# The gather of the next block's rows behind all gate and up products, its turn behind the activation's transposes, in the expert stage of a decoder layer

## What was changed

The gather of block e + 1 stands in one piece behind all gate and up products of block e, and the turn behind the transposes of the activation, ahead of the wait for their copy. ScalarE and VectorE take their work in the matching order: silu and the product with up come before the copies of the gathered rows, and on ScalarE the copy of `aT` before the copy of the turned rows. `gather` is the function that the loop's first block already used. The two new entries of the table of shared semaphores are used by nothing in the functions shown.

```diff
--- before.py
+++ after.py
@@ -183,6 +183,8 @@
     "lg_read": ("scale2_one", 1),
     "xf_ready": ("q4_ready", 1),
     "rint_ready": ("msq_ready", 2),
+    "slots_ready": ("sel_ready", 3),
+    "x_first": ("sel_ready", 4),
 }
 
 
@@ -598,9 +600,9 @@
 
             def body(e):
 
-                rows_out(e + 1)
                 dve.wait_ge(S("sg_ready"), e + 1)
                 V.tensor_tensor(AC[hi, :], SG[hi, :], bank[hi, 2, :], ALU.mult).then_inc(S("act_ready"), 1)
+                rows_out(e + 1)
                 turned_out(e + 1)
                 select(e + 2)
                 dve.wait_ge(S("y_written"), Y_FILLED + 16 * e)
@@ -671,12 +673,12 @@
                 nc.scalar.copy(xT[:, 0, :, :], bank[:, 0, :].rearrange("p (k s) -> p k s", k=4)).then_inc(S("xg_ready"), 1)
 
             def body(e):
-                rows_out(e + 1)
                 act.wait_ge(used, len(plan) + e * RING + 8)
                 nc.scalar.activation(SG[hi, :], bank[0:64, 2, :], ACT.Silu).then_inc(S("sg_ready"), 1)
-                turned_out(e + 1)
+                rows_out(e + 1)
                 act.wait_ge(S("at_ps"), e + 1)
                 nc.scalar.copy(aT, bank[:, 3, 0:256].rearrange("p (j s) -> p j s", j=4)).then_inc(S("at_ready"), 1)
+                turned_out(e + 1)
                 act.wait_ge(used, len(plan) + (e + 1) * RING)
                 act.wait_ge(S("y_written"), Y_FILLED + 16 * e)
                 nc.scalar.copy(YS[:, 0, :], bank[:, 4, :]).then_inc(S("ys_act"), 1)
@@ -714,24 +716,6 @@
                                    start=False, stop=True)
                 mm.then_inc(S("ga_ps"), 1)
 
-            def gather_samples(it):
-
-                for q in range(4):
-                    r = slice(32 * q, 32 * q + 32)
-                    mm = pe.matmul(bank[64 * (q % 2):64 * (q % 2) + 64, q // 2, :], sel[r, 2, :], H[r, 2, 0:512],
-                                   start=False, stop=True)
-                mm.then_inc(S("ga_ps"), 1)
-
-            def gather_pair(it, i):
-
-                if i == 0:
-                    pe.wait_ge(S("sel_ready"), it + 1)
-                for b in range(2):
-                    for h in range(2):
-                        q = 2 * i + h
-                        pe.matmul(bank[64 * h:64 * h + 64, i, :], sel[:, b, :], H[:, b, 512 * q:512 * q + 512],
-                                  start=(b == 0), stop=False)
-
             def turn(it):
 
                 pe.wait_ge(S("rows_ready"), 2 * it + 2)
@@ -753,16 +737,13 @@
                                        ring[:, j, 512 * (k % 4):512 * (k % 4) + 512], start=(k == 0), stop=(k == KD - 1))
                         if k % 4 == 3:
                             mm.then_inc(used, 1)
-                    if k in (3, 7):
-                        gather_pair(e + 1, k // 4)
-                    elif k == 11:
-                        gather_samples(e + 1)
-                turn(e + 1)
+                gather(e + 1)
                 pe.wait_ge(S("rint_ready"), since("rint_ready") + 3)
                 pe.wait_ge(S("act_ready"), e + 1)
                 for j in range(4):
                     mm = pe.transpose(bank[:, 3, SLOTS * j:SLOTS * j + SLOTS], AC[hi, j:FE:4], ident[hi, 64:128])
                 mm.then_inc(S("at_ps"), 1)
+                turn(e + 1)
                 pe.wait_ge(S("at_ready"), e + 1)
                 pe.wait_ge(S("ys_act"), e + 1)
                 pe.wait_ge(S("ys_dve"), e + 1)
```

## The program it belongs to

```python
def _hier_moe(h, rg_w, rg_b, re_w, re_b, w_gate, w_up, w_down):
    ...
    comb = comb.reshape(T, N_EXPERTS).astype(h.dtype)
    hg = jnp.einsum('td,edf->tef', t, w_gate)
    hu = jnp.einsum('td,edf->tef', t, w_up)
    act = jax.nn.silu(hg) * hu * comb[:, :, None]
    out = jnp.einsum('tef,efd->td', act, w_down)
    return out.reshape(B, L, D)
```

## The kernel as it stood

| what | before |
|---|---|
| median time of three runs | 1746.58 us (1746.25 to 1747.17) |
| the profiled execution's own time, and its span | 1748.22 us, 1746.4 us |
| busy: TensorE, VectorE, ScalarE | 93%, 30%, 19% |
| granted clock, mean of the span | 0.967 |
| chain that ended last | TensorE 63%, DMA 31% (27% of it the up chunks) |
| start of the first block of the loop, start of the next ones | 698.3, 726.6, 754.7 us, then every 28.08 us until 1119.7 us, the sixteenth |
| DMA rate in the slices of 43.7 us that begin at 742, 786, 829, 873, 917 and 960 us | 259, 422, 422, 375, 307, 423 GB/s |
| DMA rate in the following slices up to 1659 us | 421 or 422 GB/s |
| copy of one gathered bank (128x512): VectorE, ScalarE | 692 ns, 586 ns |

### One profiled run, no edit

The page is one execution under the profiler, slowest core; times in us unless marked ns, Lnnn a source line. Parts: engine busy times, 40 slices in busy tenths (PEclk is TensorE's granted clock), DMA queues, the critical chain, the costliest instruction groups (busy, mean ns, idle before and its releaser), DMA issues.

```text
span 1746.4 us, 23478 instructions
## 1 busy us (share of the span) xinstructions
PE 1624.3 (93%) x8925; PEld 696.9 (40%) x8926; DVE 518.3 (30%) x1467; ACT 324.3 (19%) x601; POOL 145.2 (8%) x218
## 2 busy tenths in 40 slices
PE   4999999999998997999999999999999999999984
PEld 2557555464444444333333333333333333333321
DVE  6457334231333447421211212121211112121215
ACT  3110000132223321121111111121111111111111
POOL 5001000410300400100000000000000000000010
PEclk9899999999799996999999999999999999999996
DMA  9993887952478997969997999999999999999954
GB/s 301 386 369 126 309 289 283 294 151 96 160 273 348 342 375 313 346 259 422 422 375 307 423 421 422 421 422 421 422 421 422 421 421 421 422 421 421 421 238 154
DMA packets 124903, 597.44 MB, mean 342 GB/s; under 512 B 16665, under 2 KB 21561, under 8 KB 65929
## 3 DMA queue, kind: packets, MB, share of 16 engines
q1 hardware_dynamic: 105984, 547.95, 78.8%
q0 software_dynamic: 18384, 46.05, 7.8%
q10 hardware_dynamic: 482, 2.70, 0.5%
HBM read 565.78 MB, written 43.94 MB: 349 GB/s over the span
## 4 chain that ended last, share of the span: by engine, by line
PE 63%; DMA 31%; DVE 3%; ACT 2%; issue 1%; POOL 0%; SPq 0%; POOLq 0%; DVEq 0%; ACTq 0%
DMA ring<-in_exp_w_up 27%; PE bank L752 17%; PE bank L772 6%; PE bank L2325 6%; PE bank L2233 5%; PE bank L2082 4%; PE bank L732 3%; PE bank L338 3%; DMA ring<-in_ada_w 3%; PE bank L2276 2%; PE bank L2165 2%; PE bank L2060 2%; PE bank L833 1%; PE bank L721 1%; PE bank L2072 1%
## 5 line engine op out<-in xcount | busy, mean ns | idle before, releaser
L752 PE MATMUL bank<-ring,BC 128*64 128x512 f32 x2176 | 550.6, 595 | 13.8 <-DMA ring<-in_exp_w_up 12.2
L752 PEld LDWEIGHTS bank<-ring,BC 128*64 128x64 f32 x2176 | 172.9, 137 | 350.3 <-issue 292.0
L772 PE MATMUL bank<-ring,BC 128*64 128x512 f32 x1088 | 241.0, 595 | 15.7 <-ACT BC L679 15.7
L582 DVE COPY MOD<-bank 128x512 f32<-128x512 f32 x35 | 24.2, 692 | 497.0 <-PE bank L721 493.9
L732 PE MATMUL bank<-H,BC 128*64 128x512 f32 x544 | 158.7, 592 | 0.0
L772 PEld LDWEIGHTS bank<-ring,BC 128*64 128x64 f32 x1088 | 75.1, 137 | 156.3 <-issue 135.9
L666 ACT COPY MOD<-bank 128x512 f32<-128x512 f32 x35 | 20.5, 586 | 496.2 <-PE bank L721 472.4
L540 POOL DMA_INDIRECT y_dram<-BC,y_row x34 | 32.9, 967 | 946.3 <-DVE y_row L612 830.1
L2325 PE MATMUL bank<-ring,MT 128*128 128x512 f32 x224 | 102.2, 610 | 1.0 <-issue 0.8
L2233 PE MATMUL bank<-ring,MT 128*128 128x512 f32 x192 | 85.4, 598 | 1.0 <-ACT X L1162 1.0
L732 PEld LDWEIGHTS bank<-H,BC 128*64 128x64 f32 x544 | 48.5, 137 | 77.6 <-issue 77.6
(11 more groups left out here) (539 smaller groups left out, 1553.7 us busy)
## 6 DMA issues: line engine op xcount, KB each, us to landing
ring<-in_exp_w_gate SPq DMA_DIRECT2D x128, 1024.0 KB, 24.3
ring<-in_exp_w_up SPq DMA_DIRECT2D x128, 1024.0 KB, 26.2
ring<-in_exp_w_down SPq DMA_DIRECT2D x128, 1024.0 KB, 24.7
ring<-in_ada_w SPq DMA_DIRECT2D x96, 1024.0 KB, 7.5
ring<-in_w_in SPq DMA_DIRECT2D x20, 1024.0 KB, 8.1
y_dram<-con POOLq DMA_DIRECT2D x20, 1024.0 KB, 27.4
ring<-in_w_out SPq DMA_DIRECT2D x16, 1024.0 KB, 10.3
ring<-in_ssm_glu_w SPq DMA_DIRECT2D x4, 1024.0 KB, 13.5
```

What stands on the lines that cost most here:

```text
L752: mm = pe.matmul(bank[64 * i:64 * i + 64, 2, :], xT[:, q // 2, k % 4, 64 * (q % 2):64 * (q % 2) + 64], ring[:, j, 512 * (k % 4):512 * (k % ...
L772: mm = pe.matmul(bank[64 * (c % 2):64 * (c % 2) + 64, 4 + c // 2, :], aT[:, j, :], ring[:, 8 + j, 512 * c:512 * c + 512], start=(j == 0), ...
```

## A guess before measuring

TensorE was taken to bound the loop up to about 1120 us, then the 422 GB/s weight stream. Minus 6.0 us at the restart plus 3.8 at the end gave minus 2.2, 1744.4 us, range 1741.3 to 1747.4.

## Measured

About level: a run takes 0.23% less time than it did.

The changed kernel took 1743.97 us (median of 20 runs, 1740.86 to 1747.74) against 1747.21 us for the kernel before in the same sessions (20 runs, 1743.80 to 1752.46). The ratio is 0.9977, 95% interval 0.9969 to 0.9986, that is 4.0 us less, with 2.4 to 5.4 us as bounds. The profiled execution took 1742.51 us, its span is 1740.7 us.

The account below looks back on a forecast made before the run.

Parts of the forecast that it names:

- The restart of the weight stream: Second block of the second two-block expert: the stream restarts at 926.71 us before; eight shorter blocks ahead bring minus 6.0 us.
- The time saved per block: Last up product to first down product on TensorE: 2.69 us becomes 2.0, a block 0.75 us shorter, perhaps 0.95.
- a landing near 902 us: Last up pair of the two-block expert lands about when the faster TensorE wants it; hardly more than 6.0 us allowed.
- The cost at the end: Last block: 4.5 us of gather follow the last up product; down starts 6.5 instead of 2.7 us later, plus 3.8.
- Its likeliest case: Whole kernel: time within 0.2% of the kernel before, chance 0.61; faster by more 0.28, slower 0.11.
- The way named as the strongest to a slower kernel: Late gather delays freeing of down chunks; the restart gains nothing, the end pays plus 3.8 us, 1750.4 us; slower 0.11.
- the forecast's account of a block: Gather of about 4.5 us hides silu and product; then row copies and turn, together 2.0 us, aT's copy hidden.

## Review

### Why the prediction was right in the whole and off in its parts

The prediction said 1744.4 us, 2.2 us less than the kernel before; measured were 3.2 us less by the medians and 4.0 by the ratio. The main cause of the gain is that the stream of weights, which from then on sets the time of the end, starts again 4.8 us earlier; the last block gives 3.8 us of that back. So what the prediction said of the cause holds: the change moves the end in two opposite ways. That the total came so near is in part luck, since errors of opposite sign meet in it, as shown below. Counted from the first block, two traces of each kernel give these terms.

**The restart of the weight stream: forecast minus 6.0 us, measured minus 4.8.** An expert with two blocks keeps its weights for both, so no chunk of the next expert can be asked for until the second block frees the first pair. Behind the second such expert (ninth block), from about 957 us on, the stream runs at 420 to 422 GB/s to the end of the blocks, and whatever TensorE saves there turns into waiting for chunks. With the new order in the first nine blocks alone the kernel took 1741.04 us, 7.2 us less than before (4.9 to 9.6); with the new order in all blocks but these nine it took 1750.73 us, 3.7 us more (1.7 to 5.6). In the Trainium skill, "DMA: Bandwidth & Descriptors", section "Measured (HBM→SBUF, 128 partitions, SWDGE, issued from GpSimd)", a transfer of 16 MB reaches 425 GB/s with the pair's other core idle; the 421 and 422 GB/s of the slices here agree within 1%.

The step that missed is how the saved time adds up. The time saved per block was forecast at 0.75 us (the prediction's own terms, 2.69 less 2.0 us, give 0.69) and measured as 0.84 (28.08 to 27.24). Eight such blocks make 6.7 us. But the eighth met the stream: its last up chunk landed at 899.20 us, TensorE waited, and the block took 1.86 us longer than the others (56.34 us from the start of the seventh to that of the ninth, less two times 27.24), which leaves 4.9. The prediction named this limit, a landing near 902 us in the times of the trace before, and took it to lie just beyond the 6.0 us; it lay 1.2 us short of them. With the gather behind the products TensorE wants the last pair earlier in the block (about 4.5 us, the gather's length), on top of all that the blocks before have saved. The chain of the kernel before has the last pair of the eighth block here:

```profile
909.79 3.63 PE bank L752 x16
```

Less 4.5 us and less seven blocks of 0.75 us that is 900.0 us, 2 us ahead of the forecast landing. So the prediction's own figures put the gain near 4.0 us, and not at 6.0, once the place of the gather is counted.

**The cost at the end: forecast plus 3.8 us, measured plus 3.80.** In the last block the stream sets when the last up chunk arrives. Ahead of it TensorE has slack, and there the old gather stood; the new one stands behind it. From the last silu to the first down product 2.58 us before, 6.38 after, in both traces of each kernel. With only the last two blocks in the old order it was 2.59 us again. That the old gather costs nothing ahead of the last chunk shows in the stretch from the restart to the last silu: 756.11 us in that kernel, no more than the 756.16 and 756.75 us of the changed one.

**The refill of the stream: not foreseen, minus 0.9 us.** From the restart to the last silu the stream should have taken equally long. It took 757.4 us before and 756.2 and 756.8 after. In the ninth block the old order frees a pair of chunks each 5.15 us, as a piece of the gather stands between two pairs, the new one each 3.43 us. Behind the restart the queue is empty, so the stream runs at the pace of the freeing: two chunks per 5.15 us are 407 GB/s (an estimate), per 3.43 us more than the 422 GB/s of the steady stream. In the first 28 us from the restart on, kernel before and then after (last column GB/s):

```profile
926.70:933.70 7.00, 7.00 (x36) 2.32 (x34) 0.00 (x0) 0.00 (x0) 0.00 (x0) 1.00 0.98 378
933.70:940.70 7.00, 7.00 (x38) 2.10 (x36) 0.69 (x1) 1.87 (x2) 0.00 (x0) 1.00 1.00 408
940.70:947.70 7.00, 6.16 (x34) 2.90 (x32) 3.47 (x13) 1.55 (x3) 0.00 (x0) 1.00 1.02 417
947.70:954.70 7.00, 7.00 (x36) 2.33 (x34) 0.85 (x2) 1.87 (x2) 0.96 (x1) 1.00 0.97 355
```

```profile
920.00:927.00 7.00, 7.00 (x36) 2.33 (x34) 0.00 (x0) 0.00 (x0) 0.00 (x0) 1.00 1.00 384
927.00:934.00 7.00, 7.00 (x38) 2.19 (x36) 0.69 (x1) 0.59 (x1) 0.00 (x0) 1.00 1.00 424
934.00:941.00 7.00, 6.80 (x42) 3.17 (x36) 3.47 (x13) 1.54 (x3) 0.00 (x0) 1.00 1.02 427
941.00:948.00 7.00, 7.00 (x36) 2.36 (x34) 0.85 (x2) 1.87 (x2) 0.96 (x1) 1.00 1.01 423
```

That is 10.91 and 11.61 MB in 28 us. The 408 and 424 GB/s of the second lines fit this. The 355 GB/s of the last line before come from a queue that runs dry once more: the down chunks are asked for from 946.08 us on, and between 948 and 950 us the rate is 234 GB/s. 0.70 MB at 422 GB/s are 1.7 us (an estimate), more than the 0.9 us measured to the last silu; where the rest is lost again is open. It belongs to the first nine blocks: the old order in the first nine blocks brought 757.07 us back, the new order in these nine alone gave 756.01 us.

**The clock behind the loop: not foreseen, minus 1.4 us.** From the last store to the end 50.73 us before and 49.35 after (means of two traces each). The work there is the same; the granted clock comes back to its upper level for a while earlier in the changed kernel, in both its traces, and the group of products that this meets took 8.67 us instead of 9.71 and 9.87, 1.1 of the 1.4 us. Why the clock comes back earlier is open. It does not follow from the order in the last block: with the new order there and the old one in the first nine blocks it was 50.47 us.

Together minus 4.8, minus 0.9, plus 3.8 and minus 1.4 us are minus 3.3 us, beside minus 3.2 by the medians, and inside the bounds of the ratio, minus 5.4 to minus 2.4. The forecast of minus 2.2 came from a restart taken too large by 1.2 us and from two gains of together 2.3 us that it did not foresee. Its likeliest case, a change within 0.2%, lies on the edge of what was measured: 0.23%, interval 0.14 to 0.31%.

**The way named as the strongest to a slower kernel**, a late gather that holds back the freeing of the down chunks, so that the restart gains nothing while the end is paid, did not come. Ahead of the standstill the down chunks were asked for 185.85 us behind the first block instead of 191.66, so 5.8 us earlier. The price named for it, 1750.4 us, is what the kernel with the first nine blocks in the old order took, 1750.73 us, but there the restart gains nothing because these blocks save nothing.

**The gather's new place without the turn's new place loses.** Of the forecast's account of a block (gather hides silu and product; then the wait for the copies of the rows and the turn, with the copy of `aT` hidden) all held: from the last up product to the first down product 6.50 us (902.89 to 909.39 us), forecast 6.5. The transposes stand in the wait for the row copies, of which 0.19 us are left. With the turn put back ahead of the transposes a block took 28.40 us, longer than before the change, and the kernel 1753.54 us. The other half alone, the turn behind the transposes with the gather in its old three pieces, was not run.

**Table loads are not it.** ScalarE lost 32 loads of 1.28 us, one in each turn of the main loop. Of the kernel before, the groups of ScalarE by line:

```profile
L666 ACT ACT_TABLE_LOAD x32 | 41.1, 1283 | 0.6
L676 ACT ACT_TABLE_LOAD x32 | 41.1, 1283 | 0.6
```

and after:

```profile
L677 ACT ACT_TABLE_LOAD x32 | 41.1, 1283 | 0.6
```

The Trainium skill, "ScalarE: Activation LUTs", section "What ACT_TABLE_LOAD costs", gives about 1283 ns for one, and the trace agrees. The loads lay in ScalarE's idle time: in the eighth block of the kernel before, the one ahead of silu ran from 910.46 to 911.74 us, and ScalarE then waited 1.70 us more for the up products. And the kernel with the old order in its first nine blocks had 46 loads less than the kernel before, 14 less than the changed one, and was slower than both.

### What to carry to other kernels

Find first where the stream of data stands still; time saved by an engine counts ahead of such a point and hardly behind it (only the refill gave 0.9 us here), and not further than to the landing of the last chunk that the stream had under way. Work for the next round is free ahead of a wait for data, and behind the last one it costs nearly its full length (3.8 us here, for a gather of 4.5 us), so the last round should not do it, or should do it in the old place: the kernel with only the last two blocks in the old order took 1741.42 us against 1743.97, and its last block was shorter by 3.79 us in the trace. In a trace of one execution compare distances between events, not places: the start of the loop alone varied by 7.5 us here.

### What the runs showed of the hardware that had not been expected

The stretch behind the loop, with the same instructions in all kernels, took 50.5 to 50.8 us in five traces and 49.0 to 49.4 us in three, and repeated within 0.2 us for the same kernel. Most of the difference goes with the granted clock: the second group of the last products took 8.67 us in each of the three short traces and 9.39 to 10.00 us in the five others. In all of them the clock falls to 0.50 while TensorE idles for the last store and the fetch of the results (idle for 4.77 us in the kernel before, 5.77 us in the changed one). The length of this idle time does not decide: with 5.71 us of it the stretch took 49.44 us in the second trace of the changed kernel and 50.47 us with the first nine blocks in the old order. In the three short traces it was back at 1.00 for some 3 us around the start of the second group of the last products, in the other five only about 5 to 6 us into that group. What decides it is open. A queue that has just been refilled was not at full rate at once: 378 and 384 GB/s in the first 7 us behind the restart, against 421 or 422 in the steady stream.
